# DeltaNet scan: dealing the 64x64 products of two directions out in turn

### What is the reference?

```python
a_mat = jnp.where(strict, jnp.einsum('bhncd,bhnsd->bhncs', kb, k) * decay, 0.0)
lhs = a_mat + jnp.eye(c_, dtype=a_mat.dtype)
wu = lax.linalg.triangular_solve(lhs, rhs, left_side=True, lower=True)
w, u = wu[..., :dk], wu[..., dk:]
def _delta_update(s, w_i, u_i, kt_i, gl_i):
    v_new = u_i - jnp.einsum('bhcd,bhde->bhce', w_i, s)
    s_new = s * jnp.exp(gl_i)[..., None, None] + jnp.einsum('bhcd,bhce->bhde', kt_i, v_new)
    return s_new, v_new
```

### Which lines change?

On TensorE the products x1, off and x2 of a tile are issued once for both directions, head by head with the two directions in turn; each group first waits for what both directions need. In the list, `gsum` of the next tile's backward direction moves from between the two x2 groups to ahead of both. The other engines have the same instructions, in the order of the changed list.

```diff
-                plan += y(2) + late("x2", 0) + soon("gsum", 1) + late("x2", 1) + soon("atm", 0)
+                plan += y(2) + soon("gsum", 1) + late("x2", 0) + late("x2", 1) + soon("atm", 0)
...
-                    if what == "x1":
-                        pe.wait_ge(sems[f"u_r{q}"], nth(f"u_r{q}", s_ + 1))
-                        pe.wait_ge(sems[f"u_inv{q}"], nth(f"u_inv{q}", (2 - q) * (s_ + 1)))
+                    if what == "x1" and q == 0:
+                        for q_ in range(2):
+                            pe.wait_ge(sems[f"u_r{q_}"], nth(f"u_r{q_}", s_ + 1))
+                            pe.wait_ge(sems[f"u_inv{q_}"], nth(f"u_inv{q_}", (2 - q_) * (s_ + 1)))
                         for h in range(H):
-                            m = pe.matmul(tail[have, of(h)], inv[have, h, :], b["r"][have, of(h)], start=True, stop=True, skip_group_check=True)
-                        m.then_inc(sems[f"u_tmm{q}"], tally(f"u_tmm{q}"))
-                    if what == "off":
-                        pe.wait_ge(sems[f"u_x1{q}"], nth(f"u_x1{q}", s_ + 1))
+                            for q_ in range(2):
+                                near = blocks64[q_]
+                                m = pe.matmul(ps[near, 4 + q_, of(h)], sc[q_]["inv"][near, h, :], sc[q_]["r"][near, of(h)],
+                                              start=True, stop=True, skip_group_check=True)
+                                if h == H - 1:
+                                    m.then_inc(sems[f"u_tmm{q_}"], tally(f"u_tmm{q_}"))
+                    if what == "off" and q == 0:
+                        for q_ in range(2):
+                            pe.wait_ge(sems[f"u_x1{q_}"], nth(f"u_x1{q_}", s_ + 1))
                         for h in range(H):
-                            m = pe.matmul(tail[off, 256 + h * 64:320 + h * 64], at_[have, h, off], b["vn"][have, of(h)], start=True, stop=True, skip_group_check=True)
-                        m.then_inc(sems[f"u_tmm{q}"], tally(f"u_tmm{q}"))
-                    if what == "x2":
-                        pe.wait_ge(sems[f"u_tv{q}"], nth(f"u_tv{q}", 4 * s_ + 2))
+                            for q_ in range(2):
+                                near, far = blocks64[q_], blocks64[1 - q_]
+                                m = pe.matmul(ps[far, 4 + q_, 256 + h * 64:320 + h * 64], sc[q_]["at"][s_ % kept_back(q_)][near, h, far],
+                                              sc[q_]["vn"][near, of(h)], start=True, stop=True, skip_group_check=True)
+                                if h == H - 1:
+                                    m.then_inc(sems[f"u_tmm{q_}"], tally(f"u_tmm{q_}"))
+                    if what == "x2" and q == 0:
+                        for q_ in range(2):
+                            pe.wait_ge(sems[f"u_tv{q_}"], nth(f"u_tv{q_}", 4 * s_ + 2))
                         for h in range(H):
-                            m = pe.matmul(tail[off, of(h)], inv[off, h, :], b["r"][off, of(h)], start=True, stop=True, skip_group_check=True)
-                        m.then_inc(sems[f"u_tmm{q}"], tally(f"u_tmm{q}"))
+                            for q_ in range(2):
+                                far = blocks64[1 - q_]
+                                m = pe.matmul(ps[far, 4 + q_, of(h)], sc[q_]["inv"][far, h, :], sc[q_]["r"][far, of(h)],
+                                              start=True, stop=True, skip_group_check=True)
+                                if h == H - 1:
+                                    m.then_inc(sems[f"u_tmm{q_}"], tally(f"u_tmm{q_}"))
```

More of the change, by code:

```diff
@@ L1222, in dn_scan @@
                     pair, prod, tail = ps[:, q, :], ps[:, 2 + q, :], ps[:, 4 + q, :]
-                    have, off = blocks64[q], blocks64[1 - q]
                     if what == "gsum":
```

### What does the profiler show before the change?

The page is one execution under the profiler, slowest core; times in us unless marked ns, Lnnn a source line. Parts: engine busy times, 40 slices in busy tenths (PEclk is TensorE's granted clock), DMA queues, the critical chain, the costliest instruction groups (busy, mean ns, idle before and its releaser), DMA issues.

```text
span 3913.7 us, 78656 instructions
## 1 busy us (share of the span) xinstructions
PE 3681.4 (94%) x33990; PEld 3034.6 (78%) x33990; DVE 1919.7 (49%) x3377; ACT 1100.0 (28%) x2490; POOL 991.9 (25%) x731
## 2 busy tenths in 40 slices
PE   6999999899899999999998999999899899999997
PEld 4667888677678888888886668888677678888885
DVE  3355556455565333333357454556354564444445
ACT  3454233344322111111114453252343231111111
POOL 1000100145114333333313000100254043434341
PEclk8999999899899999999998999999898899999999
DMA  4240000100100101010111120000100101111111
GB/s 185 87 173 33 23 23 14 68 4 4 45 22 33 44 32 43 32 43 32 43 41 76 65 108 23 23 12 22 51 4 4 54 33 54 43 54 43 49 48 54
DMA packets 30530, 180.54 MB, mean 46 GB/s; under 512 B 2592, under 2 KB 8224, under 8 KB 15136
## 3 DMA queue, kind: packets, MB, share of 16 engines
q1 hardware_dynamic: 28944, 173.66, 11.9%
q10 hardware_dynamic: 1296, 2.61, 0.2%
HBM read 167.87 MB, written 8.39 MB: 45 GB/s over the span
## 4 chain that ended last, share of the span: by engine, by line
PE 84%; DVE 7%; ACT 4%; issue 2%; DMA 1%; POOL 1%; ACTq 0%; DVEq 0%; POOLq 0%; SPq 0%
PE ps L1404 39%; PE ps L801 9%; PE ps L811 8%; PE ps L836 4%; PE ps L934 4%; PE ps L976 2%; PE ps L1267 2%; PE ps L1276 1%; PE ps L1241 1%; PE ps L1304 1%; PE ps L1331 1%; PE ps L1357 1%; PE ps L1019 1%; PE ps L845 1%; PE ps L1041 1%
## 5 line engine op out<-in xcount | busy, mean ns | idle before, releaser
L1404 PE MATMUL ps<-Yn_parts,ring_parts 128*128 128x512 f32 (+1 forms) x3888 | 798.7, 367 | 2.4 <-DVE Yn_parts L2673 2.1
L1404 PEld LDWEIGHTS ps<-Yn_parts,ring_parts 128*128 128x128 f32 x3888 | 671.0, 189 | 126.8 <-DVE Yn_parts L2673 5.4
L1404 PE MATMUL ps<-temp_parts,ring_parts 128*128 128x512 f32 (+1 forms) x2560 | 726.2, 369 | 5.0 <-DVE Hn_parts L2614 3.6
L2933 POOL TENSOR_TENSOR ring_parts<-ring,consts 128x2048 fp32r<-128x2048 f32 x62 | 286.6, 4623 | 1154.2 <-DMA ring<-in_ff 1154.2
L2561 DVE SCALAR_TENSOR_TENSOR Xn<-ps,mods,Xn 128x256 f32<-128x256 f32 (+1 forms) x364 | 251.7, 691 | 575.3 <-PE ps L1404 504.5
L1404 PEld LDWEIGHTS ps<-temp_parts,ring_parts 128*128 128x128 f32 x2560 | 464.8, 189 | 88.1 <-DVE Hn_parts L2614 4.1
L801 PE MATMUL ps<-ring_parts,Xn_parts 128*128 128x256 f32 x2560 | 506.8, 293 | 24.1 <-DVE Hn_parts L2172 16.2
L1404 PE MATMUL ps<-Hn_parts,ring_parts 128*128 128x512 f32 (+1 forms) x1280 | 471.6, 368 | 0.0
L801 PEld LDWEIGHTS ps<-ring_parts,Xn_parts 128*128 128x128 f32 x2560 | 419.1, 196 | 27.3 <-issue 22.6
L1976 ACT ACTIVATE Yn<-ps 128x256 f32<-128x256 f32 (+1 forms) x160 | 88.6, 554 | 1237.8 <-PE ps L1404 1237.8
L2672 DVE TENSOR_TENSOR Yn<-Yn 128x256 f32<-128x256 f32 (+1 forms) x160 | 180.5, 1128 | 400.9 <-ACT Yn_parts L1978 400.9
(11 more groups left out here) (333 smaller groups left out, 5146.2 us busy)
## 6 DMA issues: line engine op xcount, KB each, us to landing
ring<-in_ff SPq DMA_DIRECT2D x64, 1024.0 KB, 4.7
ring<-in_ada SPq DMA_DIRECT2D x22, 2048.0 KB, 9.1
ring<-in_halves SPq DMA_DIRECT2D x28, 1024.0 KB, 4.8
Xn<-in_x SPq DMA_DIRECT2D x1, 5120.0 KB, 14.8
Hn<-in_ada SPq DMA_DIRECT2D x2, 2048.0 KB, 20.8
Xn<-in_x SPq DMA_DIRECT2D x2, 2048.0 KB, 18.2
kept_x<-Xn SPq DMA_DIRECT2D x4, 1024.0 KB, 4.2
Xn<-kept_x SPq DMA_DIRECT2D x1, 4096.0 KB, 12.8
```

The source lines that it names most:

```text
L1404: m = pe.matmul(ps[:, bank, 0:hi - lo], w[a][:, k, j * P:(j + 1) * P], x[b][:, k, lo:hi], start=(k == 0 and part == 0), stop=(k == k_n - 1 ...
L2933: link(TT(by(half_hi[s]), by(half[s]), spread(ones, 1, HALF // P), ALU.mult))
```

### How fast was the old version?

| what | value |
| --- | --- |
| median of 3 runs | 3909.84 us (3905.84 to 3919.23) |
| the profiled execution's own span | 3913.7 us |
| TensorE matmul busy | 3681.4 us, 94% |
| TensorE weight load busy | 3034.6 us, 78% |
| VectorE, ScalarE, GpSimd busy | 49%, 28%, 25% |
| share of TensorE in the chain that ended last | 84% |

### What did the forecast say?

TensorE was taken to bound the DeltaNet scan: savings of 0.39 + 0.39 + 0.72 = 1.5 us a stage, partly given back to leave 1.2 us, 24 us over 20 stages, for 3886 us, range 3873 to 3903.

### What happened to the run time?

Change in run time: +0.22%.

| | median | runs |
| --- | --- | --- |
| before | 3907.51 us (3900.44 to 3919.23) | 14 |
| changed | 3916.63 us (3904.46 to 3921.62) | 14 |
| ratio | 1.0022, 95% interval 1.0014 to 1.0031 | |

Some 9 us slower, where 22 us faster was forecast. Run again later, beside fresh runs of the kernel before, the ratio was 1.0026 (1.0016 to 1.0036). The two profiled executions don't show the difference (spans 3913.4 and 3913.7 us; the one of before was among its slower ones), so their rows are read for what happens inside a stage, and the times are taken from the sets of runs.

What follows compares the result with a forecast made beforehand.

Steps and rivals of the forecast that it cites:

- groups shorter by 1.5 us: DeltaNet scan, TensorE: x1 and off each fall from 0.89 to 0.5 us, two x2 groups become one of 0.5.
- later starts: Each scan stage: off starts 0.2 to 0.3 us later, direction 0's state update waits for joint x2; 1.2 us remains.
- The step that failed: DeltaNet scan: TensorE goes group to group while ACT, DVE and POOL wait, so 1.2 us a stage, 24 us, arrives.
- the joint wait of off for both ScalarE copies: Before off: both x1 copies take 0.78 us, only u's group of about 0.7 between; off 0.2 to 0.3 us later.
- The rival in the prediction: Scan: 64x64 weight loads don't overlap, groups stay 0.9 us, joint waits add 0.4 us a stage; 3918 us, no own chance.

### Why was the prediction wrong?

**What was forecast:** 3886 us, from groups shorter by 1.5 us in each of 20 scan stages, less 0.3 us for later starts.

**The shorter groups: right in kind, a quarter too large.** The products of two directions in different quarters of the array do overlap, loads too: eight instructions in one quarter went at 76 ns each, sixteen dealt out at 38 ns. x1 and off went from 0.89 to 0.61 us each a stage, the x2 groups from 1.21 to 0.61, together 1.16 us and not 1.5; a dealt-out group takes 0.61 us, not 0.5. The Trainium skill, page "TensorE: Matmul & The Clock Gate", section "Part 3: Packing small matmuls — row/col tiling", says that a weight load overlaps running matmuls only where the row group differs; the halving from 76 to 38 ns agrees. Half of x2's gain needs no dealing out: with only gsum moved away from between them, the two x2 groups took 0.90 us.

**The step that failed: time saved on TensorE was taken as time saved in the stage.** It was forecast that 1.2 of 1.5 us would arrive, on the ground that TensorE goes from group to group and so bounds the scan. Of the 1.16 us, stages without low-clock time kept 0.2 to 0.4 us (23.1 to 22.7 and 22.9, each with a standard error of 0.15 to 0.25). The rest turned into waits: distances over 0.24 us from one matmul's start to the next rose from 5.5 to 6.4 and 6.6 us a stage. Some 0.3 us of it is the joint wait of off for both ScalarE copies, which was forecast. Most of the remainder lies inside groups and ends by "issue", that is by nothing the profile shows (1.4 us a full-clock stage before, 1.8 and 2.0 changed). In the list of matmul instructions these stalls come 126 or 127 apart, or a multiple of it, and after the short distances never sooner than 3.3 us after the last one; the DMA queue named "instruction" carries packets of 16 KB. In the kernel before, from 800 to 1000 us, 51 such packets came while TensorE ran 6506 matmul instructions and 6499 loads, 255 to a packet. The Trainium skill, page "Advanced Engine Details and Errata", section "ISA Cache", gives a cache line of 16 KB, or 256 instructions; 127 matmuls with their 127 loads fit that, so it is likely that TensorE waited here for its own instructions. No run changed the number of instructions to show it.

**What turned no gain into a loss, the main cause: the granted clock.** TensorE's clock fell to its lower level, 1.2 GHz, more often inside the scan: for 83 us of the two scans before, and for 101 and 129 us in the two profiles of the changed kernel. Over the runs of one chip the mean clock was 0.9658 before (23 runs) and 0.9627 changed (12 runs), which is 25 us more at the low level (2 x (1 - clock) x time: 268 and 293 us). In single stages a drop of 10.2 us lengthened the stage by about 3.4 us, and over the 128 stages of the eight profiles a us at the low clock goes with 0.36 us of stage. So 25 us make 8 to 9 us, and at most 12.5, half of it; the measured loss was 8.5 to 11 us. Among 31 runs of the unchanged kernel 0.001 of clock already goes with 2.3 us, from 3900.8 us at 0.971 to 3923.9 at 0.960; by that the fall of 0.003 is 7 us of the 11 of the later comparison. The sum does not close exactly: with the 4 to 8 us that 20 stages shorter by 0.2 to 0.4 us would give back, the clock's 8 to 9 us leave 0 to 5 us of loss. Where the other few microseconds lie was not found, and the stage means are too coarse to say. In two profiles, from chips on which the kernel before took 3915.8 and 3914.6 us, the changed kernel's scans took 24.6 us longer than those of the kernel with only gsum moved, while their full-clock stages were equally long (22.9 and 22.8 us); 129 against 80 us of low clock lay in them, which at 0.36 us each is some 17 of the 24.6 us.

Two runs tested the clock from both sides. With half of the columns of these products left out in the kernel before, the same number of instructions, no joint waits and groups only 0.17 us a stage shorter, the clock fell to 0.9571 and the time rose by 0.43%. With two unused 256-column matmuls added to each stage of the changed kernel, some 25 us of extra work, the clock rose to 0.9678 and the loss went from 0.22% and 0.26% to 0.11% (0.01% to 0.21%), though part of that work only filled waits. Less work for the array made this program slower; more work did not, and probably made it a little faster. The forecast put the clock at nothing. The kernel before already had such products, two of 384 columns a stage whose results nobody reads; they could have been a hint that the clock matters here. The Trainium skill, page "TensorE: Matmul & The Clock Gate", has, in its section "HAM oscillation — how this bites in real kernels", a kernel that loses the clock again and again through waits for DMA; here the gaps inside the stages were under 2 us and came from ScalarE and "issue", and the clock fell all the same.

**Which part of the change.** gsum moved alone: 0.9991. x2 joined and dealt as well: 1.0008. All three joined but not dealt: 1.0023. All joined and dealt: 1.0022 and 1.0026. So the loss comes with the joining, of x1 and off above all, and dealing out gains nothing net. In full-clock stages joining without dealing out costs some 0.2 us (22.8 to 23.0, no more than the standard error of these means), 4 us over 20 stages; that run's clock was 0.9632 against 0.9663, which by the 2.3 us per 0.001 makes 7 us more. Together that is 11 of the 12.7 us between the mean spans of the two. Why joining lowers the clock stays open. Shorter groups alone don't explain it, for with gsum moved alone they were nearly as short as joined and not dealt (2.68 and 2.62 us a stage for the three) and the clock did not fall; nor does the wait for ScalarE, which delayed off by only 0.06 us in the joined run.

**The rival in the prediction** gave 3918 us, near the measured time, for the wrong reason: it had the loads not overlapping and the groups staying at 0.9 us. They overlapped.

### What carries over to other kernels?

Before you shorten an engine that looks 94% busy, ask what it will do with the time: if the next thing is a wait, the time is not saved, and on TensorE it can cost the clock. Look for stretches with dips of the clock in them or nearby, or with unused products put in, and there judge a change by time at the low clock as well as by group lengths. Joining two independent chains in one group and dealing them out saves array time, but makes each wait for the later one; try the reordering that lets separate groups stand back to back first, since it gave half of x2's gain with no joint wait.

### What was not expected of the hardware?

- Eight 64x64 float32 instructions in one quarter of the array take 76 ns each with 64 moving columns and 72 with 32 (0.61 and 0.58 us for an x2 group): the columns don't set the pace, the unchanged weight loads probably do, and fewer columns gave the array less to do in about the same time.
- Matmul instructions of 32x32 run at 11 ns each in a burst (64 in 0.69 us), but at multiples of some 127 matmul instructions one can come 0.3 to 1.6 us late with nothing in the profile to wait for.
- Busy time is no measure of work when the clock moves: 212.39 us busy of 220 at clock 0.77 held 6246 matmul instructions, 205.02 us at 0.97 held 7144.
